# Square root and reciprocal for a norm's factors, in place of logarithm and exponential

## What was changed

ScalarE takes a square root of `xs` instead of a logarithm, and no longer an exponential. VectorE takes the reciprocal of that root, which is the first value of `y`, and does the same Newton step behind it. The semaphore counts stay as they were. The scaling by 2^20 that one caller had for the logarithm is dropped.

```diff
-def rsqrt_act(act, c, xs, t, y, done, n, scaled=False):
+def rsqrt_act(act, c, xs, t, done, n):
 
     act.wait_ge(done, n)
-    act.activation(t, xs, ACT.Ln, scale=LN_SCALE if scaled else 1.0).then_inc(done, 1)
-    act.wait_ge(done, n + 1)
-    act.activation(y, t, ACT.Exp, scale=-0.5, **({"bias": vec(c, "log_half_scale")} if scaled else {})).then_inc(done, 1)
+    act.activation(t, xs, ACT.Sqrt).then_inc(done, 1)
 
 
 def rsqrt_dve(dve, xs, t, y, done, n):
 
+    dve.wait_ge(done, n + 1)
+    dve.reciprocal(y, t).then_inc(done, 1)
     dve.wait_ge(done, n + 2)
     dve.tensor_tensor(t, xs, y, ALU.mult).then_inc(done, 1)
     dve.wait_ge(done, n + 3)
...
-    rsqrt_act(act, c, c.n1_xs[:, col], c.n1_t[:, col], c.n1_y[:, col], S["n1_y"], ROOT * i + 1)
+    rsqrt_act(act, c, c.n1_xs[:, col], c.n1_t[:, col], S["n1_y"], ROOT * i + 1)
...
-    rsqrt_act(act, c, c.r_xs[:, col], c.r_t[:, col], c.r_y[:, col], S["kk_y"], ROOT * g + 1, scaled=True)
+    rsqrt_act(act, c, c.r_xs[:, col], c.r_t[:, col], S["kk_y"], ROOT * g + 1)
...
```

More of the change, by code:

```diff
@@ L713, in norm2_act @@
     col = slice(0, GROUPS[g][1])
-    rsqrt_act(act, c, c.n2_xs[:, col], c.n2_t[:, col], c.n2_y[:, col], c.S["n2_y"], ROOT * g + 1)
+    rsqrt_act(act, c, c.n2_xs[:, col], c.n2_t[:, col], c.S["n2_y"], ROOT * g + 1)
     yield
@@ L735, in memory_act @@
     yield
-    rsqrt_act(act, c, c.mk_xs, c.mk_t1, c.mk_y, S["mk_y"], 1)
+    rsqrt_act(act, c, c.mk_xs, c.mk_t1, S["mk_y"], 1)
     yield from idle(MEM_STEPS - 1)
@@ L800, in keys_act @@
     yield
-    rsqrt_act(act, c, c.k_xs[:, 0:T], c.k_t[:, 0:T], c.k_y[:, 0:T], S["k_y"], KEY_SIGNALS * g + 1)
+    rsqrt_act(act, c, c.k_xs[:, 0:T], c.k_t[:, 0:T], S["k_y"], KEY_SIGNALS * g + 1)
     yield from idle(KEY_STEPS - 1)
@@ L1204, in rounded @@
                        ACT.Copy).then_inc(S["o_hi"], 1)
-    rsqrt_act(act, c, c.q_xs[:, :, :], c.q_t[:, :, :], c.q_y[:, :, :], S["q_scale"], QUERY_SIGNALS * g + 1)
+    rsqrt_act(act, c, c.q_xs[:, :, :], c.q_t[:, :, :], S["q_scale"], QUERY_SIGNALS * g + 1)
     yield
@@ L1927, in post_act @@
     yield
-    rsqrt_act(act, c, c.g_xs[:, col], c.g_t[:, col], c.g_y[:, col], S["gn_y"], ROOT * g + 1)
+    rsqrt_act(act, c, c.g_xs[:, col], c.g_t[:, col], S["gn_y"], ROOT * g + 1)
     yield from idle(3)
```

## The program it belongs to

```python
def _rms(x, g):
    xf = x.astype(jnp.float32)
    y = xf * lax.rsqrt(jnp.mean(xf * xf, axis=-1, keepdims=True) + RMS_EPS)
    return (y * g.astype(jnp.float32)).astype(x.dtype)
...
    kk = kk / jnp.maximum(jnp.sqrt(jnp.sum(kk * kk, axis=-1, keepdims=True)), 1e-12)
...
    o = ((o - mean) * lax.rsqrt(var + GN_EPS)).reshape(B, T, RWKV_W) * ln_g.astype(jnp.float32) + ln_b.astype(jnp.float32)
```

## Where the time went without the edit

| what | before |
| --- | --- |
| time, median of 3 | 2161.18 us (2160.21 to 2166.73) |
| the profiled execution's own time | 2159.54 us |
| its span in the profile | 2157.7 us |
| TensorE (PE) matmul busy | 2084.4 us (97%) |
| VectorE (DVE) busy | 1277.6 us (59%) |
| ScalarE (ACT) busy | 907.2 us (42%) |
| GpSimd (POOL) busy | 147.7 us (7%) |
| chain that ended last | PE 86%, DVE 6%, ACT 2%, DMA 2%, issue 2% |

### One profiled run, no edit

How to read it: one execution, slowest core, us unless ns; L and a number is a source line. 1 busy time by engine, 2 the same in 40 slices (tenths; PEclk the granted TensorE clock), 3 DMA queues, 4 the chain that set the end, 5 groups by cost and what they waited for, 6 DMA issues and landing times.

```text
span 2157.7 us, 41418 instructions
## 1 busy us (share of the span) xinstructions
PE 2084.4 (97%) x17507; PEld 1997.0 (93%) x17507; DVE 1277.6 (59%) x2100; ACT 907.2 (42%) x1450; POOL 147.7 (7%) x238
## 2 busy tenths in 40 slices
PE   5999999999999999999999999999899999999999
PEld 5899899899999998989989999999798899899999
DVE  6566653656666535674454676654376644577753
ACT  5455333345444334543333544443354333354542
POOL 1000011001111000000000011100000010011110
PEclk9999999999999999999999999999899999999999
DMA  4422211344334452231124444345522212444444
GB/s 162 148 82 79 75 51 60 103 147 125 127 126 159 142 167 69 69 89 56 51 69 141 128 127 128 127 155 152 150 79 74 79 56 82 152 146 149 148 155 134
DMA packets 86248, 243.83 MB, mean 113 GB/s; under 512 B 11312, under 2 KB 24880, under 8 KB 86064
## 3 DMA queue, kind: packets, MB, share of 16 engines
q1 hardware_dynamic: 86064, 241.19, 35.9%
HBM read 235.06 MB, written 6.09 MB: 112 GB/s over the span
## 4 chain that ended last, share of the span: by engine, by line
PE 86%; DVE 6%; ACT 2%; DMA 2%; issue 2%; SPq 1%; DVEq 0%; ACTq 0%
PE sums L300 23%; PE sums L302 22%; PE sums L301 22%; PE px L1456 5%; PE ps_o L1004 2%; DMA raw<-w_branch 1%; DVE w_lo L473 1%; PE ps_t L981 1%; PE px L1469 1%; PE pz L1732 1%; PE ps_s L964 1%; PE ps_s L967 1%; ACT w_hi L318 1%; DMA raw<-w_attn 1%; PE px L1477 1%
## 5 line engine op out<-in xcount | busy, mean ns | idle before, releaser
L300 PE MATMUL sums<-x_hi,w_hi 128*128 128x384 f32 (+1 forms) x2208 | 743.7, 337 | 37.0 <-DVE q L495 15.0
L301 PE MATMUL sums<-x_lo,w_hi 128*128 128x384 f32 (+1 forms) x2208 | 724.9, 328 | 0.0
L302 PE MATMUL sums<-x_hi,w_lo 128*128 128x384 f32 (+1 forms) x2208 | 724.8, 328 | 0.0
L473 DVE TENSOR_TENSOR w_lo<-raw,w_hi 128x1024 fp32r<-128x1024 f32 (+2 forms) x449 | 523.9, 1167 | 313.8 <-ACT w_hi L318 313.4
L318 ACT ACTIVATE w_hi<-raw 128x1024 fp32r<-128x1024 f32 (+1 forms) x452 | 441.0, 977 | 521.4 <-PE sums L302 293.0
L300 PEld LDWEIGHTS sums<-x_hi,w_hi 128*128 128x128 f32 x2208 | 418.5, 190 | 54.5 <-issue 43.5
L301 PEld LDWEIGHTS sums<-x_lo,w_hi 128*128 128x128 f32 x2208 | 419.0, 190 | 1.7
L302 PEld LDWEIGHTS sums<-x_hi,w_lo 128*128 128x128 f32 x2208 | 418.3, 189 | 0.0
L300 PE MATMUL sums<-h_hi,w_hi 128*128 128x384 f32 (+1 forms) x528 | 172.6, 327 | 0.0
L302 PE MATMUL sums<-h_hi,w_lo 128*128 128x384 f32 (+1 forms) x528 | 172.1, 326 | 0.0
L301 PE MATMUL sums<-h_lo,w_hi 128*128 128x384 f32 (+1 forms) x528 | 172.1, 326 | 0.0
(11 more groups left out here) (302 smaller groups left out, 2531.9 us busy)
## 6 DMA issues: line engine op xcount, KB each, us to landing
raw<-w_up SPq DMA_DIRECT2D x132, 512.0 KB, 3.5
raw<-w_gate SPq DMA_DIRECT2D x72, 512.0 KB, 3.6
raw<-w_down SPq DMA_DIRECT2D x48, 512.0 KB, 3.6
raw<-w_rwkv SPq DMA_DIRECT2D x42, 512.0 KB, 3.6
raw<-w_branch SPq DMA_DIRECT2D x72, 256.0 KB, 2.8
raw<-w_attn SPq DMA_DIRECT2D x30, 512.0 KB, 3.7
raw<-w_out SPq DMA_DIRECT2D x24, 512.0 KB, 3.6
raw<-w_down_end SPq DMA_DIRECT2D x24, 384.0 KB, 3.0
```

The source lines that it names most:

```text
L300: pe.matmul(out, wh[:, ws], n.hi[:, k, :], start=(n.begins and k == 0), stop=False)
L301: pe.matmul(out, wh[:, ws], n.lo[:, k, :], start=False, stop=False)
L302: mm = pe.matmul(out, wl[:, ws], n.hi[:, k, :], start=False, stop=(n.ends and k == n.kt - 1))
L473: dve.tensor_tensor(lo_of(c, u), raw_of(c, u), hi_of(c, u).bitcast(F32), ALU.subtract).then_inc(S["w_lo_dve"], 1)
```

## A guess before measuring

TensorE's stream of dense units was taken to bound the kernel; start 0.6, second norms 1.8, memory keys 4 and late weights 2 to 4 us made 8 to 10 us slower, about 2171 us, between 2155 and 2183.

## On the chip

Run time went up by 0.69%.

| what | before | after |
| --- | --- | --- |
| time, median | 2160.21 us (2159.59 to 2166.73, 5 runs) | 2177.88 us (2174.19 to 2179.24, 5 runs) |
| ratio | | 1.0069 (95% interval 1.0052 to 1.0085) |
| profiled execution, its span | 2159.54 us, 2157.7 us | 2178.13 us, 2176.3 us |
| PE, DVE, ACT busy | 2084.4, 1277.6, 907.2 us | 2092.8, 1322.5, 874.4 us |

What follows compares the result with a forecast made beforehand.

Steps and rivals of the forecast that it cites:

- The price of a reciprocal: VectorE's reciprocal at every norm: estimated 6.4 ns a column, 2.4 us for 384 columns and 6.5 us for 1024.
- the sum by eight cycles: All counted norms, with the reciprocal at a repeat count of 8 (3.2 us for 384 columns): some 15 us slower.
- The memory keys: Norm of the memory keys, 1024 columns: chain grows by 4.2 us, counted as 4 us of loss.
- The start: First norm, where x_lo ends TensorE's 7.1 us wait: 0.6 us longer.
- The second norm: Second norm of each group, where a_raw ends TensorE's waits of 4.3 us together: three norms, 1.8 us longer.
- the term for kk and the keys: Keys and kk norms: VectorE, standing in the norm, delivers split weights late, 2 to 4 us.
- The way to the other side: Exposed norms: 20 ns are a fixed cost, each gains 1.3 us, five or six give 2154 us; faster 0.14.
- the table loads would return mostly in idle time: ScalarE: some removed loads return when tanh or exp is next wanted, mostly in its idle time; no size given.

## Review

### Why the prediction was right in its direction and short in its size

**The main cause is the reciprocal's length on VectorE, at the places where VectorE or TensorE had no slack.** The change made the kernel 17.7 us slower between the medians (2160.21 to 2177.88 us), 15 us by the ratio of 1.0069; the forecast was 8 to 10 us slower, about 2171 us. With every reciprocal replaced by a cheap VectorE instruction, and all else of the change kept, it took 2155.09 us, a ratio of 0.9976 to the kernel before: some 20 us less than with the reciprocal. With the old logarithm and exponential at the memory keys, the keys, kk and the second norm, and the reciprocal left at the ten other places, its ratio to the kernel before was 1.0005 (0.9990 to 1.0020).

**The price of a reciprocal** held. The estimate from a four-column reciprocal in the old trace, which took 20 ns more than an addition or subtraction of that size, was 6.4 ns a column, 2.4 us for 384 columns and 6.5 us for 1024. The trace shows 2.55 and 6.55 us, 6.25 ns a column. The Trainium skill, "VectorE: DVE Perf Modes" (the fixed hardware budget), says that the reciprocal is an iterative divide with a repeat count of 8; taken as eight cycles a column at that page's 0.96 GHz, 384 columns would last 3.2 us, an estimate. The measured 6.25 ns a column is six such cycles, so the measurement decides. That the sum by eight cycles, some 15 us, meets the measured loss is luck, as its price did not hold.

**The memory keys** were sized rightly. The forecast was 4 us: a reciprocal of 6.55 us in place of a load of 1.28 and an exponential of 1.06. From that norm's mean square to mv, the copy of the memory values that TensorE waits for, VectorE took 16.20 us in place of 11.98, and 11.97 again with that norm alone put back.

**The start** was forecast at 0.6 us longer, and TensorE's wait there grew by 0.8 (7.1 to 7.9 us). **The second norm** was forecast at 1.8 us; its three waits grew by 1.9 (4.3 to 6.2 us).

**The step that failed was the term for kk and the keys,** 2 to 4 us for split weights that VectorE, held up in the norm of the keys or of kk (the recurrence's normalized key), delivers late. It took every norm's chain as a reciprocal put in place of an exponential and a load, about 0.6 us more. That holds only where VectorE stood waiting for ScalarE. At the keys it did: TensorE's waits behind that norm grew by 0.75 us in the first group and 0.68 in the second, and in the third no such growth shows. At kk it did not. In the kernel before, in the first group, ScalarE had the factor ready at 217.07 us, and VectorE, busy with scans and split weights, took it up at 221.60: what the change removed there was free, and the whole reciprocal was added. The stage behind the mean square went from 10.83 to 13.41 us, from 10.83 to 13.42 and from 10.21 to 11.41, 6.4 us in the three groups for kk alone, and TensorE's matmul behind it came later by as much; with only kk put back, all three were again 10.83, 10.83 and 10.21 us. The table loads moved by the change are not what it was: with the cheap instruction and the same loads the stages took 11.22, 11.23 and 9.57 us. The measured terms (start 0.8, second norm 1.9, memory keys 4.2, kk 6.4, keys 1.4 us) add up to 14.7 us.

**What the sum didn't hold was TensorE's clock.** Behind the second norm of the first two groups, the granted clock averaged 0.83 and 0.86 over 10 us after the wait had grown from 1.35 to 2.09 us; in the kernel before, and with the second norm put back, it was 1.00 there. Matmuls that take 0.33 us took 0.53, and the two stretches cost some 1.6 us each in that profile. The Trainium skill, "TensorE: Matmul & The Clock Gate" (the HAM clock gate), tells of a clock that falls to half when the array idles; the trace bears that out in part, as at the second norm it followed the longer waits only five times in nine. Half clock stands at other places too, in the kernel before as well: the granted clock over the whole profile is 0.990 before and 0.987 after. That is 21.6 and 28.3 us of clock not granted, an estimate from the two spans, so up to 7 us of the 18.6 us between these two profiles can be clock. TensorE's busy time, 8.4 us more for the same 17507 matmuls, fits that. Over the executions the difference is smaller. The clock averaged 0.9882 in five of the change and 0.9895 in 17 of the kernel before, some 3 us by the same working. It was also 0.9882 in the ten with the cheap instruction, which were faster all the same, so the clock is not the main cause. How much of it the second norm brings on average stays open, as the run that put that norm back (2174.00 us, ratio 1.0058, 1.0044 to 1.0072) can't be told from the change by time.

**The way to the other side,** a reciprocal at the multiplication's rate and 2154 us, was about the right time for that condition: the cheap instruction, faster still than the multiplication (0.36 us beside 0.56), gave 2155.09 us. It did not come about because the 20 ns were a price per column. That the table loads would return mostly in idle time held in the main: nine loads moved ahead of tanh and the attention's exponential, and with them in place that kernel was still faster than the one before, by a ratio of 0.9976 (0.9965 to 0.9987). Three of the nine did not return in idle time: at kk TensorE waited 0.56, 0.56 and 0.87 us for a tanh behind such a load, less than the 2.6, 2.6 and 1.2 us by which the longer stage on VectorE held it up there.

### What to carry to other kernels

Before trading work from one engine to another, look at which of the two stands waiting at each place where it is used. Where the receiving engine waits, the price is the difference of the two; where it is busy, what is removed can be free and what is added counts whole on that engine. Whether it counts in the kernel's time depends on who waits behind it: at kk TensorE did, and 6.4 us were lost, while at the group norm three reciprocals were added whole as well and the kernel that kept them lost nothing that could be measured. An instruction's price at a tiny size can give its cost per column if the price of a simple instruction of the same size is taken off: in this one case 20 ns over four columns foretold 2.4 us, and 2.55 us came.

### What the runs showed of the hardware that was not expected

- Square roots with no tanh, exponential or gelu between them share a table. Twenty square roots took 12 loads, where twenty logarithms and twenty exponentials had taken 40, a load ahead of each. The Trainium skill, "ScalarE: Activation LUTs" (table sets), knows a set that holds both exp and ln; the trace before shows this kernel loading a table for each all the same.
- At the second norm, a wait of TensorE of 2.0 to 2.1 us was followed by a stretch at half clock in 5 of 9 cases, one of 1.3 to 1.6 us in none of 9.
